# Eight raw, three rounded and three rest slots for the weight stream, rounded slots given back before the last products

**Profiler page.** How to read it: one execution, slowest core, us unless ns; L and a number is a source line. 1 busy time by engine, 2 the same in 40 slices (tenths; PEclk the granted TensorE clock), 3 DMA queues, 4 the chain that set the end, 5 groups by cost and what they waited for, 6 DMA issues and landing times.

```text
span 662.6 us, 9552 instructions; the slowest of 8 cores (660.8 to 662.6 us)
## 1 busy us (share of the span) xinstructions
PE 623.5 (94%) x2896; PEld 510.5 (77%) x2896; DVE 516.8 (78%) x475; ACT 475.4 (72%) x519; POOL 18.6 (3%) x42
## 2 busy tenths in 40 slices
PE   1939999999999999999999899999999999999996
PEld 1728888887787887888888688888778788788874
DVE  2648887888988378978798787887898837898885
ACT  3687677787877368767777877777887736877774
POOL 0100000010100010000000000000010000000000
PEclk9988999999999999999999899999999999999998
DMA  8999999999999659999999999999999976999990
GB/s 227 336 336 342 329 328 343 340 318 343 330 327 348 249 180 319 329 351 340 342 336 333 321 332 340 334 339 346 334 332 324 333 267 173 330 338 347 343 339 29
DMA packets 30144, 207.50 MB, mean 313 GB/s; under 512 B 3754, under 2 KB 3754, under 8 KB 5776
## 3 DMA queue, kind: packets, MB, share of 16 engines
q1 hardware_dynamic: 27760, 199.11, 88.8%
q0 software_dynamic: 2192, 7.72, 3.9%
q10 hardware_dynamic: 144, 0.06, 0.0%
HBM read 205.75 MB, written 1.12 MB: 312 GB/s over the span
## 4 chain that ended last, share of the span: by engine, by line
PE 75%; DMA 9%; ACT 7%; issue 4%; DVE 3%; SPq 1%; ACTq 0%; DVEq 0%
PE psum L832 23%; PE psum L835 22%; PE psum L841 22%; DMA raw<-in_weights 9%; PE psum L849 3%; ACT w_hi L485 2%; PE psum L1002 2%; PE psum L989 2%; ACT w_hi L480 1%; DVE w_lo L671 1%; SPq L403 1%; ACT L554 1%; ACT gate L554 1%; DVE u_rows L746 0%; DVE hidden L729 0%
## 5 line engine op out<-in xcount | busy, mean ns | idle before, releaser
L671 DVE TENSOR_TENSOR w_lo<-raw,w_hi 128x2048 fp32r<-128x2048 f32 x172 | 389.4, 2284 | 13.8 <-ACT w_hi L485 13.6
L485 ACT ACTIVATE w_hi<-raw 128x2048 fp32r<-128x2048 f32 x172 | 328.2, 1916 | 60.8 <-PE psum L841 30.9
L832 PE MATMUL psum<-w_hi,x_hi 128*128 128x512 f32 x448 | 181.4, 405 | 3.1 <-ACT w_hi L485 2.1
L835 PE MATMUL psum<-w_hi,x_lo 128*128 128x512 f32 x448 | 176.6, 394 | 0.0
L841 PE MATMUL psum<-w_lo,x_hi 128*128 128x512 f32 x448 | 121.4, 393 | 0.6 <-DVE w_lo L671 0.6
L832 PEld LDWEIGHTS psum<-w_hi,x_hi 128*128 128x128 f32 x448 | 84.8, 189 | 23.6 <-issue 7.2
L841 PEld LDWEIGHTS psum<-w_lo,x_hi 128*128 128x128 f32 x448 | 85.0, 190 | 19.5 <-issue 1.4
L835 PEld LDWEIGHTS psum<-w_hi,x_lo 128*128 128x128 f32 x448 | 85.2, 190 | 16.1
L832 PE MATMUL psum<-w_hi,y_hi 128*128 128x512 f32 x240 | 94.4, 393 | 0.0
L835 PE MATMUL psum<-w_hi,y_lo 128*128 128x512 f32 x240 | 93.5, 390 | 0.0
L841 PE MATMUL psum<-w_lo,y_hi 128*128 128x512 f32 x240 | 74.0, 389 | 0.0
(11 more groups left out here) (106 smaller groups left out, 401.9 us busy)
## 6 DMA issues: line engine op xcount, KB each, us to landing
raw<-in_weights SPq DMA_DIRECT2D x188, 1024.0 KB, 10.2
cache_t<-in_cache_k_t POOLq DMA_DIRECT2D x2, 1024.0 KB, 11.5
rows_in<-in_cache_v POOLq DMA_DIRECT2D x2, 1024.0 KB, 14.5
rows_in<-in_mem_t SPq DMA_DIRECT2D x2, 512.0 KB, 9.6
cache_t<-in_mem POOLq DMA_DIRECT2D x1, 1024.0 KB, 18.1
pool_w<-in_pool_w POOLq DMA_DIRECT2D x2, 256.0 KB, 8.0
keys_t<-in_x_t SPq DMA_DIRECT2D x1, 448.0 KB, 14.1
x<-in_x POOLq DMA_DIRECT2D x1, 448.0 KB, 10.5
```

Source lines behind the costliest of these rows:

```text
L485: last = act.activation(w_hi[:, i % N_SPLIT, :], raw[:, i % N_RAW, :], ACT.Copy)
L671: last = dve.tensor_tensor(w_lo[:, i % N_SPLIT, :], raw[:, i % N_RAW, :], w_hi[:, i % N_SPLIT, :].bitcast(f32), ALU.subtract)
L832: pe.matmul(out, a_hi, hi[:, cols], start=first, stop=False)
L835: pe.matmul(out, a_lo, hi[:, cols], start=False, stop=False)
```

**Starting point.**

- time, median of 3: 666.13 us
- profiled execution: 664.26 us, span 662.6 us
- TensorE busy: 623.5 us (94%), granted clock 0.987
- VectorE busy: 516.8 us (78%)
- ScalarE busy: 475.4 us (72%)
- weight transfers, q1: 199.11 MB, 88.8% of 16 engines' span
- rounding of one plain unit (L485): 1916 ns, x172
- rest of one plain unit (L671): 2284 ns, x172
- one unit of weights, issue to landing: 10.2 us (median)

**Task.**

```python
def layer(x, l, conv_prefix, pool_prefix, pos0, mk, mv):
    x = x + 0.5 * swiglu_ffn(rms_norm(x, ffn_norm[l, 0]), ffn_w_in[l, 0], ffn_w_out[l, 0])
    mix, conv_state, pool_state = token_mix(rms_norm(x, mix_norm[l]), conv_prefix, pool_prefix, pos0,
                                            mix_w_in[l], conv_w[l], pool_w[l], pool_scale[l], mix_w_out[l])
    x = x + mix
    x = x + cross_attend(rms_norm(x, xattn_norm[l]), mk, mv, xattn_wq[l], xattn_wo[l])
    x = x + 0.5 * swiglu_ffn(rms_norm(x, ffn_norm[l, 1]), ffn_w_in[l, 1], ffn_w_out[l, 1])
    return x, conv_state, pool_state
```

**Change tried.** The raw slots become eight, the rounded slots three, the slots of rests three. A new semaphore, `hi_used`, is raised by the last matmul that reads a unit's `w_hi`, ahead of the matmuls with `w_lo`. ScalarE waits for it (and for the rest of that unit) before it rounds unit i into the slot of unit i-3; VectorE waits for the whole use of unit i-3 before it makes the rest of unit i. The two lists of places follow. Index expressions change from `i % N_SPLIT` to `i % N_HI` or `i % N_LO`; those hunks are cut.

```diff
-N_RAW, N_SPLIT = 6, 4
+N_RAW, N_HI, N_LO = 8, 3, 3
...
-HI_BEFORE = [max(FIRST_STEP[max(i - AHEAD, 0)], LAST_STEP[i - N_SPLIT] + 1 if i >= N_SPLIT else 0) for i in range(len(UNITS))]
-LO_BEFORE = [max(HI_BEFORE[i], FIRST_STEP[max(i - AHEAD + 1, 0)]) for i in range(len(UNITS))]
+HI_BEFORE = [max(FIRST_STEP[max(i - AHEAD, 0)], LAST_STEP[i - N_HI] if i >= N_HI else 0) for i in range(len(UNITS))]
+LO_BEFORE = [max(HI_BEFORE[i], FIRST_STEP[max(i - AHEAD + 1, 0)], LAST_STEP[i - N_LO] + 1 if i >= N_LO else 0) for i in range(len(UNITS))]
...
                 act.wait_ge(raw_full[i % N_RAW], 16 * (i // N_RAW + 1))
-                if i >= N_SPLIT:
-                    wait_used(act, i - N_SPLIT)
+                if i >= N_HI:
+                    act.wait_ge(split_lo, i - N_HI + 1)
+                    act.wait_ge(hi_used, i - N_HI + 1)
...
                 if i:
                     dve.wait_ge(split_hi, i + 1)
+                if i >= N_LO:
+                    wait_used(dve, i - N_LO)
...
-            def three_passes(i, pieces):
+            def three_passes(i, pieces, ends=True):
...
-                    pe.matmul(out, a_lo, hi[:, cols], start=False, stop=False)
+                    inst = pe.matmul(out, a_lo, hi[:, cols], start=False, stop=False)
+                if ends:
+                    inst.then_inc(hi_used, 1)
                 if i:
                     pe.wait_ge(split_lo, i + 1)
...
-                                             quarter(2 * half + c), j + c == 0, j == NJ - 1 and c == 1) for c in range(2)])
+                                             quarter(2 * half + c), j + c == 0, j == NJ - 1 and c == 1) for c in range(2)], half == 1)
```

More of the change, by code:

```diff
@@ L254, in program @@
         raw = sb("raw", [P, N_RAW, UNIT])
-        w_hi = sb("w_hi", [P, N_SPLIT, UNIT], f32r)
-        w_lo = sb("w_lo", [P, N_SPLIT, UNIT], f32r)
+        w_hi = sb("w_hi", [P, N_HI, UNIT], f32r)
+        w_lo = sb("w_lo", [P, N_LO, UNIT], f32r)
         x = sb("x", [P, D])
@@ L337, in program @@
         raw_full = [sem(f"raw_full{i}") for i in range(N_RAW)]
-        split_hi, split_lo, unit_used = sem("split_hi"), sem("split_lo"), sem("unit_used")
+        split_hi, split_lo, unit_used, hi_used = sem("split_hi"), sem("split_lo"), sem("unit_used"), sem("hi_used")
         x_loaded, ident_loaded, mats_loaded, par_loaded = sem("x_loaded"), sem("ident_loaded"), sem("mats_loaded"), sem("par_loaded")
@@ L479, in split @@
                         cols = slice(c * 512, (c + 1) * 512)
-                        last = act.activation(w_hi[:, i % N_SPLIT, cols], raw[:, i % N_RAW, cols], ACT.Copy,
+                        last = act.activation(w_hi[:, i % N_HI, cols], raw[:, i % N_RAW, cols], ACT.Copy,
                                               scale=column(mem_gain(i) + c))
@@ L484, in split @@
                 else:
-                    last = act.activation(w_hi[:, i % N_SPLIT, :], raw[:, i % N_RAW, :], ACT.Copy)
+                    last = act.activation(w_hi[:, i % N_HI, :], raw[:, i % N_RAW, :], ACT.Copy)
                 last.then_inc(split_hi, 1)
@@ L665, in split @@
                             dve.wait_ge(split_hi, 1)
-                        last = rest(w_lo[:, i % N_SPLIT, cols], raw[:, i % N_RAW, cols], w_hi[:, i % N_SPLIT, cols],
+                        last = rest(w_lo[:, i % N_LO, cols], raw[:, i % N_RAW, cols], w_hi[:, i % N_HI, cols],
                                     column(mem_gain(i) + c))
@@ L670, in split @@
                 else:
-                    last = dve.tensor_tensor(w_lo[:, i % N_SPLIT, :], raw[:, i % N_RAW, :], w_hi[:, i % N_SPLIT, :].bitcast(f32),
+                    last = dve.tensor_tensor(w_lo[:, i % N_LO, :], raw[:, i % N_RAW, :], w_hi[:, i % N_HI, :].bitcast(f32),
                                              ALU.subtract)
@@ L823, in _ @@
         def _(pe):
-            def three_passes(i, pieces):
-                hi, lo = w_hi[:, i % N_SPLIT, :], w_lo[:, i % N_SPLIT, :]
+            def three_passes(i, pieces, ends=True):
+                hi, lo = w_hi[:, i % N_HI, :], w_lo[:, i % N_LO, :]
                 if i:
@@ L921, in _ @@
                     last = three_passes(i, [(acc(half), y_hi[:, k, :], y_lo[:, k, :], quarter(k % 4),
-                                             first and k % 2 == 0, last_part and k % 2 == 1) for k in ks])
+                                             first and k % 2 == 0, last_part and k % 2 == 1) for k in ks], sub == 1)
                     if sub:
@@ L932, in _ @@
                     last = three_passes(i, [(kv_bank(m), m_hi[:, k, m * P:(m + 1) * P], m_lo[:, k, m * P:(m + 1) * P], quarter(k % 4),
-                                             k == 0, k == KC - 1) for k in range(4 * part, 4 * part + 4)])
+                                             k == 0, k == KC - 1) for k in range(4 * part, 4 * part + 4)], m == MT - 1)
                     if part:
```

**Outcome.** New time over old: 1.0129, so slower.

The changed kernel takes 674.43 us (median of 5), the kernel before 666.13 us beside it; the ratio of the two is 1.0129, 95% interval 1.0115 to 1.0142. The change costs about 8 us.

The account below looks back on a forecast made before the run. TensorE was taken to bound the kernel where the change acts. From 666.1 us, 1.3 came off for deeper raw slots and 1.8 was added for later roundings at block starts: 666.6 us, range 663.0 to 670.5.

Parts of the forecast that it names:

- the wait is harmless in mid-block: Inside blocks: ScalarE already waits there 29.9 us in 36 places before rounding, and more does no harm; no loss counted.
- seven block starts at 0.8 would be 5.6 us; with fill work behind several of them I count a third, 1.8 us: Block starts: later roundings put ScalarE about 0.8 us back ahead of norm and copies; fill work leaves 1.8 us added.
- The rival: All seven block starts: later roundings meet a full TensorE queue, nothing absorbed, 5.6 us added, 670.4 us; chance of slower 0.32.
- the gain of two more raw slots: Weights fetched ahead near 220 to 240 and 540 remove TensorE's late-weight idle at 630 to 650: 1.3 us off.

**Why the prediction was wrong.**

**What set the time.** The changed kernel took 674.43 us in place of 666.13; I had forecast 666.6 us, range 663.0 to 670.5. The cause is that with three rounded slots ScalarE may round unit i only when TensorE is through unit i-3's products with its rounded weights, 1.8 us later than before. Added alone to the kernel before, with all its slots, this wait (with its places in ScalarE's order) made it 1.26% slower (679.62 against 671.7 us on another chip; interval 0.89 to 1.63), as much as the change's 1.29%. With a fourth rounded slot, seven raw slots and the three rest slots kept, the loss was gone (665.78 us on that chip).

**Right: where and how it costs.** The prediction said that the wait is harmless in mid-block and that at block starts a waiting rounding stands in ScalarE's program order ahead of work that TensorE needs next. The starts of the same matmuls in the two traces show just that: no loss inside blocks, though ScalarE waited 115.5 us for TensorE in place of 29.9, and a loss at each of the seven starts. With the wait put back for 14 units alone, two at each start, in a kernel with four rounded slots, 8.0 us were lost there, and 0.7 without these waits. The Trainium skill says under "Trainium Architecture — The Big Picture", section "Inside one NeuronCore", that each engine has its own instruction stream and that the engines meet only at semaphores; this case's trace agrees: the wait delays everything behind it on ScalarE (`x_hi` 1.62 us after its transposes in place of 0.64), and TensorE only where it needs that.

**The step that failed: "seven block starts at 0.8 would be 5.6 us; with fill work behind several of them I count a third, 1.8 us".** Both the price and the share were too small. A start cost 1.2 to 1.8 us, 1.57 in the mean on the slowest core, because the wait strikes at two places there. The second is the one that I had worked out: a rounding holds back the second half of x (0.5 us of TensorE's time at each start). The first I had missed: behind a mix or an attention the last rounding of the old block holds back the first half of x (1.0 us), and behind an FFN a rounding holds back the last hidden rows (0.8 us). The rest is smaller shifts, such as a gate in a mix for which TensorE waits 0.80 us in place of 0.47. And next to nothing was absorbed: at one start some 0.3 us came back, and all seven lost time. TensorE takes the transposes and what follows in one order, so a late `x_lo` stops it (11 waits, 5.5 us in all, where there had been none), and fill work that comes later in the order can't help. The term was 11.0 us, not 1.8 (9.3 to 9.4 on the four cores whose clock did not drop at the second layer's start).

**The rival's mechanism was the right one, too small.** The strongest way to the other side was that nothing is absorbed, 670.4 us. With 11.0 in place of its 5.6 us and the measured gain of 1.9 it would have been 675.2 us, near the 674.43 measured. That it comes so near is in part chance: the two traces also differ by 1.2 us before the first block start and by the profiled execution of the kernel before being a short one (664.26 us).

**Nearly right: the gain of two more raw slots.** It was put at 1.3 us, the idle time of TensorE at 630 to 650. By equal steps the changed kernel wins 1.9 us between 628 and 650 us (12.22 to 10.35 us late), against the slowest core of the kernel before; its other cores gain up to 1.1 us on that one there, so against them it is 0.8 to 1.9 us. With six raw slots and all else as changed, one core won none (10.51 to 10.56). The two slots gave a lead of 2.0 MB of weights when the ring was full; the stretch around 220 to 240 itself was no faster (252 GB/s over equal steps in both kernels), and as forecast little of the lead reached the end.

**Not the rest slots, not the transfers in flight.** VectorE waited 13.2 us for its three rest slots in the variant with seven raw and four rounded slots, which by equal steps cost 0.7 us at most. With six raw slots in place of eight the changed kernel was as much slower than the kernel before (ratio 1.0131).

**Not ScalarE's order alone.** With the roundings moved behind the activations of x and the norm, it took 689.68 us against 671.7 of the kernel before: the roundings piled up behind the norm, and TensorE waited 2.42 us for a gate. Other orders were not run. What had protected the block starts was that ScalarE was done with its roundings and waited for TensorE's transposes (1.19 and 1.27 us idle before each half). The wait that comes with three slots spent that lead and more.

**What to carry to other kernels.**

Giving a slot back earlier doesn't replace a slot: here a release after two thirds of a unit, with one slot fewer, still came 1.8 us later than the release of the unit before it. Before taking a slot away, look in the trace for the places where the engine that fills it waits for its consumer just ahead of short urgent work; the idle time there (1.2 us here) is the whole margin, and every such wait in a row has to be counted, also the last one of the block before. Idle time of a producer (ScalarE, 72% busy) may be what keeps the engine that bounds the kernel 94% busy.

**What the runs showed that I had not expected.**

The variant with seven raw and four rounded slots was faster than the kernel before on one chip (665.78 against 671.7 us, ratio 0.9918, 0.9887 to 0.9949). There the cores of the kernel before were uneven (661.9 to 671.6 us), as were those of the two other kernels with six raw slots, the kernel before with the wait added and the changed kernel with six (671.9 to 680.1 us). Those with seven raw slots were not (659.5 to 664.7 us), nor were those with eight and the roundings moved (683.6 to 688.6 us). On another chip the kernel before was even (659.5 to 664.1 us for cores at a granted clock of 0.98 or more). That a deeper raw ring evens out late transfers is the likely reading. A trace bears it out: in the changed kernel with six raw slots, one core's roundings waited for weights five times in a row between 450 and 465 us (1.32, 0.53, 1.49, 0.80 and 0.87 us), and its TensorE fell 3.5 us behind there, where another core of the same execution lost nothing. It stays open, since the faster variant also has an earlier release of rounded slots and a rest slot fewer, and was not run on an even chip.

Where roundings piled up, TensorE's clock fell too. Windows of the kernel with the roundings moved (us, busy us and instructions of TensorE, its weight loads, VectorE, ScalarE and GpSimd, granted clock, DMA share, GB/s), and its TensorE in the first of them:

```profile
200.00:220.00 20.00, 17.54 (x73) 13.25 (x72) 16.47 (x22) 15.54 (x22) 0.72 (x1) 0.93 1.00 329
260.00:300.00 40.00, 37.58 (x161) 29.97 (x160) 32.20 (x28) 29.52 (x32) 0.00 (x0) 0.96 0.93 298
```

```profile
215.56 0.57 PE L856 MATMUL psum<-mats,qp 112*128 112x112 f32 x4 [1.85 <-ACT qp L595]
...
216.68 0.40 PE L840 MATMUL psum<-w_hi,m_lo 128*128 128x512 f32 x1
...
217.66 0.63 PE L837 MATMUL psum<-w_hi,m_hi 128*128 128x512 f32 x1
```

TensorE stood idle for 2.46 us of the first stretch and 2.42 of the second, and the granted clock is 0.93 and 0.96 there, where the changed kernel has 1.00 in both with 0.66 and 0.98 us idle. Behind the 1.85 us of waiting that end at 215.56, matmuls go from 0.40 to 0.63 us each: the granted clock is 0.50 from 217 to 220 us, the lower of its two levels (1.2 GHz). The Trainium skill, under "TensorE: Matmul & The Clock Gate", section "What's actually happening", says that the clock is set by how busy the array has been recently; the rows agree, and here the two long stalls cost more than their own length.
